# Finishing a mixture-of-experts layer on token rows: gates, residual and final norm moved into the group loop, stored by indirect DMA

**Profiler page.** The page is one execution under the profiler, slowest core; times in us unless marked ns, Lnnn a source line. Parts: engine busy times, 40 slices in busy tenths (PEclk is TensorE's granted clock), DMA queues, the critical chain, the costliest instruction groups (busy, mean ns, idle before and its releaser), DMA issues.

```text
span 646.4 us, 9206 instructions
## 1 busy us (share of the span) xinstructions
PE 607.9 (94%) x3498; PEld 428.3 (66%) x3498; DVE 320.1 (50%) x669; ACT 211.3 (33%) x408; POOL 22.9 (4%) x37
## 2 busy tenths in 40 slices
PE   2879999979999999999999999999999999999983
PEld 1577888868999999899988763444344444454342
DVE  1272369966867657264663734233433252233126
ACT  4282333115655445244431420222122212221122
POOL 1000024000000000000021100000000000000000
PEclk9979999979999999999999889999999999999988
DMA  8996888968009206445047929699999999999702
GB/s 331 387 345 232 286 317 285 310 194 232 2 1 269 67 2 186 141 131 195 1 131 268 382 69 363 255 330 410 421 410 379 407 420 411 391 392 417 284 3 97
DMA packets 84958, 164.09 MB, mean 254 GB/s; under 512 B 10404, under 2 KB 50744, under 8 KB 84920
## 3 DMA queue, kind: packets, MB, share of 16 engines
q1 hardware_dynamic: 82632, 162.49, 69.1%
q10 hardware_dynamic: 2288, 1.08, 0.6%
HBM read 161.46 MB, written 2.10 MB: 253 GB/s over the span
## 4 chain that ended last, share of the span: by engine, by line
PE 90%; DVE 4%; DMA 2%; ACT 2%; issue 2%; SPq 0%; ACTq 0%; DVEq 0%
PE ps L2037 18%; PE ps L1565 14%; PE ps L1567 13%; PE ps L1566 13%; PE ps L2062 9%; PE ps L1603 3%; PE ps L2019 1%; PE ps L2009 1%; PE ps L2010 1%; DMA raw<-w_mod 1%; DMA x_tok<-x_sample 1%; PE ps L1969 1%; PE ps L1912 1%; PE ps L2020 1%; PE ps L1683 1%
## 5 line engine op out<-in xcount | busy, mean ns | idle before, releaser
L1565 PE MATMUL ps<-h_hi,w_hi 128*128 128x384 f32 x288 | 100.7, 350 | 0.3 <-DVE w_lo L536 0.3
L1567 PE MATMUL ps<-h_hi,w_lo 128*128 128x384 f32 x288 | 97.4, 338 | 0.0
L1566 PE MATMUL ps<-h_lo,w_hi 128*128 128x384 f32 x288 | 97.2, 337 | 0.0
L536 DVE TENSOR_TENSOR w_lo<-raw,w_hi 128x1024 fp32r<-128x1024 f32 (+1 forms) x66 | 72.6, 1112 | 23.9 <-ACT w_hi L526 23.3
L2037 PE MATMUL ps<-raw,xp 128*64 128x512 f32 x320 | 73.9, 599 | 0.0
L526 ACT ACTIVATE w_hi<-raw 128x1024 fp32r<-128x1024 f32 (+1 forms) x66 | 61.6, 948 | 22.2 <-DMA raw<-w_in 19.8
L1565 PEld LDWEIGHTS ps<-h_hi,w_hi 128*128 128x128 f32 x288 | 54.1, 188 | 6.6 <-issue 4.9
L1566 PEld LDWEIGHTS ps<-h_lo,w_hi 128*128 128x128 f32 x288 | 54.1, 188 | 0.6 <-issue 0.5
L1567 PEld LDWEIGHTS ps<-h_hi,w_lo 128*128 128x128 f32 x288 | 54.1, 188 | 0.0
L2037 PEld LDWEIGHTS ps<-raw,xp 128*64 128x64 f32 x320 | 20.9, 136 | 37.8 <-issue 37.7
L1455 DVE SCALAR_TENSOR_TENSOR xT<-ps,modT,xT 128x128 f32<-128x128 f32 x80 | 28.0, 412 | 22.0 <-PE ps L2020 21.9
(11 more groups left out here) (360 smaller groups left out, 1090.0 us busy)
## 6 DMA issues: line engine op xcount, KB each, us to landing
raw<-w SPq DMA_DIRECT2D x80, 512.0 KB, 7.5
raw<-w_mod SPq DMA_DIRECT2D x24, 1024.0 KB, 7.2
raw_m<-w SPq DMA_DIRECT2D x16, 1024.0 KB, 9.1
raw<-w_in SPq DMA_DIRECT2D x28, 512.0 KB, 6.8
raw_o<-w SPq DMA_DIRECT2D x16, 512.0 KB, 11.2
raw<-w SPq DMA_DIRECT2D x8, 1024.0 KB, 15.3
raw<-w_in SPq DMA_DIRECT2D x7, 1024.0 KB, 9.1
raw<-w_out SPq DMA_DIRECT2D x4, 1024.0 KB, 6.4
```

The lines of the kernel that those rows point to most:

```text
L536: eng.tensor_tensor(cut_chunk(w_lo, kind, i % SPLIT), raw_chunk(kind, s % RING, part), cut_chunk(w_hi, kind, i % SPLIT).bitcast(F32), ALU. ...
L1565: pe.matmul(out, a_hi, b_hi, start=start, stop=False)
L1566: pe.matmul(out, a_hi, b_lo, start=False, stop=False)
L1567: return pe.matmul(out, a_lo, b_hi, start=False, stop=stop)
```

**Starting point.**

| what | value |
|---|---|
| time, median of 3 | 648.44 us (647.53 to 648.8) |
| profiled execution | 648.18 us, span 646.4 us |
| TensorE busy | 607.9 us (94%) |
| VectorE, ScalarE, GpSimd busy | 320.1, 211.3, 22.9 us |
| DMA | 164.09 MB, mean 254 GB/s |

**Task.**

```python
    x = x + mod[:, 2] * (merged @ w_out)
    h2 = rms_norm(x, norm2_g) * (1 + mod[:, 4]) + mod[:, 3]
    x = x + mod[:, 5] * hier_moe(h2, ...)      # top-1 of 4 groups, top-2 of 8 experts in the group
    ...
    y_prompt = rms_norm(xp, final_g)           # 128 x 1024
    y_sample = rms_norm(xs, final_g)           # 256 x 1024
```

**Modification.** The sums of a group stay on token rows. A group's residual rows are kept when it is gathered (`res_next`, moved by GpSimd to `res`), which is possible since the transposes before the experts now turn `xT` itself, and the scale row of each token's segment is multiplied on afterwards. Scale and gate rows come from a small DRAM scratch, written and read once, and are brought to each token's row by a matmul of depth 4 (`scale_rows`, `gate_rows`). Inside the next item VectorE multiplies the sums with the gate rows and adds `res`, ScalarE takes the squares and the root, VectorE applies norm and `final_g`, and GpSimd stores the rows with two indirect DMAs, one for each output, in which row numbers outside the output are skipped. `selT`, `put_back`, `add_back`, the final transposes and the three plain stores are gone. `moved` counts the groups whose store has landed and whose successor's rows are in place. The semaphores' declarations, the constants, the first group's halves and the branch for overfull experts are cut from the diff.

```diff
         w_lo = R.tile("w_lo", [P, SPLIT, CH], F32R)
         raw_m = Region(base + 4 * RING * SLOT, 8 * SLOT).tile("raw_m", [P, 2, SLOT])
         xp = Region(base + 4 * (RING + 2) * SLOT, 8 * SLOT).tile("xp", [P, KT, EPG * CAP])
+        x_at = R.at
         xT = R.tile("xT", [P, KT, N])
+        res = Region(x_at, 4 * D).tile("res", [P, D])
+        res_next = Region(x_at + 4 * D, 4 * D).tile("res_next", [P, D])
+        fg_b = Region(x_at + 8 * D, 4 * D).tile("fg_b", [P, D])
...
+            def store(done):
+                pool.indirect_dma_start(y_prompt[0], bass.IndirectOffsetOnAxis(ap=rows[:, 0:1], axis=0), hg[:], None,
+                                        bounds_check=NCTX - 1, oob_is_err=False).then_inc(done, 16)
+                pool.indirect_dma_start(y_sample[0], bass.IndirectOffsetOnAxis(ap=rows[:, 1:2], axis=0), hg[:], None,
+                                        bounds_check=NLAT - 1, oob_is_err=False).then_inc(done, 16)
+            def group(it, first=False, second=False):
+                pool.wait_ge(out_ready, it + 1)
+                pool.tensor_tensor(fin[:, 7:8], fin[:, 6:7], fin[:, 6:7], ALU.mult)
+                if not first:
+                    store(stored)
+                    pool.wait_ge(stored, it * 32)
+                pool.wait_ge(res_ready, it + 2)
+                pool.wait_ge(seg_ready, it + 1)
+                pool.tensor_tensor(seg[:], seg_next[:], ones[0:SG, :], ALU.mult)
+                if not second:
+                    pool.tensor_copy(res[:], res_next[:])
+                pool.tensor_scalar(rows[:], cmb[:, C_OUT:CX], -1.0, float(NLAT), ALU.mult, ALU.add).then_inc(moved, 1)
+
+            group(0, first=True)
+            for it in range(1, GROUPS):
+                group(it)
...
+            pool.wait_ge(y_fin, 5)
+            store(store_end)
+            pool.wait_ge(store_end, 32)
...
+                    act.wait_ge(scale_ready, 2)
+                    act.dma_start(sg_scratch.rearrange("v r (k p) -> p (v r) k", p=P),
+                                  sg_t[:].rearrange("p v h a k -> p (v h a) k").bitcast(F32),
+                                  allow_slow_non_contiguous=True).then_inc(sg_out, 16)
...
+            def seg_copy(nx, bank=7, at=SEG_COL):
+                act.wait_ge(seg_done, nx + 1)
+                act.activation(seg_next[:], ps[0:SG, bank, at:at + P], ACT.Copy).then_inc(seg_ready, 1)
             def cmb_copy(nx):
                 act.wait_ge(weighted, nx)
+                act.wait_ge(moved, nx + 1)
+                seg_copy(nx)
                 act.activation(cmb[:], ps[:, 7, 0:CX], ACT.Copy).then_inc(cmb_ready, 1)
-                act.wait_ge(cmb_ready, nx)
-                seg_part()
+            def scale_copy(nx):
+                act.wait_ge(scale_done, nx + 2)
+                act.wait_ge(moved, nx + 1)
+                act.activation(hg[:], ps[:, 6:8, :].rearrange("p a n -> p (a n)"), ACT.Copy).then_inc(scale_out, 1)
+            def res_copy(nx):
+                act.wait_ge(hg_full, 2 * nx + 3)
+                act.activation(res_next[:], ps[:, 6:8, :].rearrange("p a n -> p (a n)"), ACT.Copy).then_inc(res_ready, 1)
...
-                act.wait_ge(scattered, it * STEPS + 1)
-                act.activation(ys_hi[:], ps[:, 4:6, :].rearrange("p a n -> p (a n)"), ACT.Copy).then_inc(ys_hi_ready, 1)
+                act.wait_ge(gate_done, it + 1)
+                act.activation(hg[:], ps[:, 2:4, :].rearrange("p a n -> p (a n)"), ACT.Copy).then_inc(gate_out, 1)
...
+                act.wait_ge(res_full, it + 1)
+                act.activation(hg[:], res[:], ACT.Square, accum_out=fin[:, 0:1]).then_inc(out_std, 1)
+                act.wait_ge(out_std, 2 * it + 1)
+                act.activation(fin[:, 3:4], fin[:, 0:1], ACT.Sqrt, bias=eps_t[:, 0:1], scale=1.0 / D).then_inc(out_std, 1)
                 tanh_e(1)
                 y_high(0)
-                act.wait_ge(sel_turned, it + 1)
-                act.activation(selT[:], ps[:, 6, 0:N], ACT.Copy).then_inc(selT_ready, 1)
                 hd_copy(1)
                 if not last:
                     cmb_copy(it + 1)
                 tanh_e(2)
                 y_high(1)
                 if not last:
+                    scale_copy(it + 1)
+                hd_copy(2)
+                if not last:
+                    res_copy(it + 1)
...
+            act.wait_ge(y_last, 2)
+            act.activation(hg[:], ps[:, 0:2, :].rearrange("p a n -> p (a n)"), ACT.Copy).then_inc(y_hi_last, 1)
...
+            act.wait_ge(y_fin, 2)
+            act.activation(hg[:, 0:512], res[:, 0:512], ACT.Square, accum_out=fin[:, 0:1]).then_inc(y_hi_last, 1)
+            act.wait_ge(y_fin, 3)
+            link(act.activation(hg[:, 512:D], res[:, 512:D], ACT.Square, accum_out=fin[:, 1:2]))
+            act.wait_ge(y_fin, 4)
+            act.activation(fin[:, 3:4], fin[:, 1:2], ACT.Sqrt, bias=fin[:, 4:5], scale=1.0 / D).then_inc(y_hi_last, 1)
...
             def hg_scaled(nx, bank=6):
+                dve.wait_ge(scale_out, nx + 2)
                 dve.wait_ge(gathered, nx + 2)
-                dve.wait_ge(seg_shift, nx + 1)
                 dve.scalar_tensor_tensor(out=hg[:], in0=ps[:, bank:bank + 2, :].rearrange("p a n -> p (a n)"),
-                                         scalar=cmb[:, C_R:C_R + 1], in1=hg[:], op0=ALU.mult, op1=ALU.add).then_inc(hg_full, 1)
...
-                dve.wait_ge(ys_hi_ready, it + 1)
-                dve.tensor_tensor(ys_lo[:], ps[:, 4:6, :].rearrange("p a n -> p (a n)"), ys_hi[:].bitcast(F32),
-                                  ALU.subtract).then_inc(ys_ready, 1)
+                dve.wait_ge(scattered, it * STEPS + 1)
+                dve.wait_ge(gate_out, it + 1)
+                dve.wait_ge(moved, it + 1)
+                ys = ps[:, 4:6, :].rearrange("p a n -> p (a n)")
+                link_item(dve.tensor_tensor(ys, ys, hg[:], ALU.mult))
+                dve.tensor_tensor(res[:], ys, res[:], ALU.add).then_inc(res_full, 1)
                 hid_e(0)
-                for k in range(KT):
-                    add_back(k, 6 + k % 2, combined, it * KT + k + 1, added)
+                dve.wait_ge(out_std, 2 * it + 2)
+                link_item(dve.reciprocal(fin[:, 3:4], fin[:, 3:4]))
+                dve.wait_ge(fg_in, 16)
+                dve.scalar_tensor_tensor(out=hg[:], in0=res[:], scalar=fin[:, 3:4], in1=fg_b[:], op0=ALU.mult, op1=ALU.mult)\
+                    .then_inc(out_ready, 1)
                 hid_e(1)
                 y_low(0)
                 if not last:
-                    dve.wait_ge(sel_turned, it + 1)
                     select(it + 1)
                 hid_e(2)
+                dve.wait_ge(moved, it + 2)
                 if not last:
                     select_e(it + 1)
...
+                dve.wait_ge(dve_step, step - 1 + half)
+                dve.tensor_tensor(res[:, cols], ps[:, 4 + half, :], res[:, cols], ALU.add).then_inc(y_fin, 1)
+            dve.wait_ge(y_hi_last, 3)
+            dve.tensor_scalar(fin[:, 4:5], fin[:, 0:1], 1.0 / D, EPS, ALU.mult, ALU.add).then_inc(y_fin, 1)
+            dve.wait_ge(y_hi_last, 4)
+            link(dve.reciprocal(fin[:, 3:4], fin[:, 3:4]))
             dve.wait_ge(fg_in, 16)
-            out_banks = (0, 2, 4)
-            for t in range(NT):
-                dve.wait_ge(std_ready, t + 3)
-                link(dve.reciprocal(fin[:, 3 + t:4 + t], fin[:, 3 + t:4 + t]))
-                dve.scalar_tensor_tensor(out=out_tiles[t],
-                                         in0=ps[:, out_banks[t]:out_banks[t] + 2, :].rearrange("p a n -> p (a n)"),
-                                         scalar=fin[:, 3 + t:4 + t], in1=fg_b[:], op0=ALU.mult, op1=ALU.mult)\
-                    .then_inc(out_ready, 1)
+            dve.scalar_tensor_tensor(out=hg[:], in0=res[:], scalar=fin[:, 3:4], in1=fg_b[:], op0=ALU.mult, op1=ALU.mult)\
+                .then_inc(y_fin, 1)
...
-                return pe.transpose(ps[:, T_BANK[half][t], c:c + P], xs[:, k, P * t:P * t + P], ident[:])
+                return pe.transpose(ps[:, T_BANK[half][t], c:c + P], xT[:, k, P * t:P * t + P], ident[:])
...
+            def segments(bank=7, at=SEG_COL):
+                for t in range(NT):
+                    ins = pe.matmul(ps[0:SG, bank, at:at + P], seg_of[:, min(t, 1), :], sel[:, t, :], start=t == 0, stop=t == NT - 1)
+                ins.then_inc(seg_done, 1)
+            def scale_rows(nx):
+                pe.wait_ge(seg_ready, nx + 1)
+                pe.wait_ge(sel_e_ready, nx + 1)
+                for half in range(2):
+                    ins = pe.matmul(ps[:, 6 + half, :], seg_next[0:4, :], sg_rows[0:4, 512 * half:512 * half + 512],
+                                    start=True, stop=True)
+                ins.then_inc(scale_done, 1)
+            def gate_rows(bank):
+                for half in range(2):
+                    ins = pe.matmul(ps[:, bank + half, :], seg[G_ROW:SG, :], sg_rows[G_ROW:SG, 512 * half:512 * half + 512],
```

(132 more changed lines are left out.)

122 lines of the change are left out of this document (59 added, 63 removed).

**Forecast.** TensorE was taken to bound the kernel inside an item, with the weights' DMA close behind. 648.4 - 7.6 (items) - 6.5 (end) + 1.7 (ahead of the items) = 636 us, between 628 and 645.

**Effect.** New time over old: 0.9764, so faster.

The new kernel takes 633.33 us (median of 4 runs, 630.86 to 634.3) against 648.4 us: ratio 0.9764, 95% interval 0.9733 to 0.9794, so 15 us faster. The forecast was 636 us, between 628 and 645. The profiled execution took 633.81 us, its span 632.1 us.

What follows compares the result with a forecast made beforehand.

Steps and rivals of the forecast that it cites:

- 7.6 us from the items: In the four items: 13.6 us net from TensorE, less 3 us for the DMA's limit and 3 us for a new wait.
- That TensorE paces the items: Inside an item TensorE bounds the kernel: the same matmul comes 62.3 us later each item, with no wait for weights.
- The net size: TensorE work per item: about 4.6 us removed, about 1.2 us added, net 3.4 us, 13.6 us in four.
- The charge of 3 us for the new waits behind the stores: In the items: ScalarE may not copy the next group's marks before two indirect stores land; 3 us charged in all.
- The charge of 3 us for the DMA's limit: In the items: 25.2 MB at 418 GB/s keeps an item from falling much below 60.2 us for long; 3 us off.
- The loss ahead of the experts: Ahead of the items: one more VectorE pass for each half of the first group costs about 1.7 us.
- The ending: After the last scatter: old 17.7 us; new steps to about 634.3, then two indirect stores, about 5 us; 6.5 us less.
- The strongest way to the other side: Two items: indirect stores land 10 us late, ScalarE then TensorE wait, DMA's lead lost, 653 us; chance of slower 0.09.

**Why the prediction was right, and which of its steps were not.**

**The main cause is matmul time taken off TensorE inside the expert items, 9.9 of the 14.3 us between the two traces; the shorter ending gives 6.8 us, and the stage ahead of the experts takes 2.4 us back.** Sixteen such matmuls put back into each item cost 12.0 us. The forecast was 636 us, made of 7.6 us from the items, 6.5 us from the ending and 1.7 us lost ahead of them; 633.3 us was measured.

**That TensorE paces the items was right.** Sixteen matmuls of 384 columns put back into each item of the new kernel, writing banks that nobody reads, brought the time from 633.33 to 645.37 us; TensorE waited for weights nowhere in those items, and the stream fell to 335 to 362 GB/s in five of the 4 us stretches. The old kernel with the put_back matmuls and their additions left out took 633.61 us, and its four items lost 14.3 us. The net size was too large: 3.4 us an item was forecast, and the second and third item, 62.4 us on the mean before and 59.8 us after, gained 2.6 us, which makes 10.5 us in four and not 13.6 us. The same items take 58.5 us with put_back and its additions left out; with the 0.48 us of the turn of sel that makes 4.3 us removed, where 4.6 us was forecast: a gap of 1.11 us, the one that holds the hid_turn as well, had been taken for all four double steps of put_back, and the other three are 0.90 us. So the new gate, scale and segment matmuls and the waits around them cost 4.3 - 2.6 = 1.7 us an item, where 1.2 us had been charged. This is the term that was mis-sized most: its four matmuls of 512 columns had been priced at 0.23 us each, and the trace shows 0.66 us for each pair of them.

**The charge of 3 us for the new waits behind the stores was too high.** The forecast had ScalarE kept from the next group's marks until two indirect stores had landed. ScalarE did wait, 4.7 us in each of two items, since a store lands 6.8 to 7.5 us after its issue behind the weights. But TensorE had half a pair's up matmuls (3.6 us) to do before it wanted the marks, and lost 0.3 us in all. Without these stores the kernel took 631.32 us, 2.0 us less with intervals that overlap; item by item the two traces give 1.6 us to the stores, 0.8 us of it by way of the weights' stream. The step that failed is the place of the need: the wait was priced where ScalarE meets it, not where TensorE does.

**The charge of 3 us for the DMA's limit named a real limit and was too large for this trace.** The estimate was that an item cannot stay below 60.2 us for long. Items of 59.7 us ran, on the ring's lead. In the old kernel's trace the rate falls below 400 GB/s in nine of the 4 us stretches between 448 and 604 us, and in the new one's it never falls below 409: there the stream has no idle stretch left. The last weights land 17 to 18 us after an issue at 593 us in both kernels, but the old one used them at 620.2 us and the new one at 613.5 us: of a lead of about 10 us, 3 us are left there, and none at the pair before. At that third pair of the last item the profiled execution waited 0.8 us for weights; the one with the scratch store moved waited 1.4 us there, where an estimate from the landing of the up weights before them (2.10 MB at 415 GB/s, 5.05 us after 597.73 us) puts it; the one with the last store issued by SyncE waited 3.2 us in its last item. The Trainium skill, in "DMA: Bandwidth & Descriptors", section "Where 436 GB/s comes from", puts the ceiling of the fabric at 435 GB/s. The trace stays a little under it: the new kernel's 4 us stretches from 448 to 604 us stand between 409 and 424 GB/s at a share of 1.02 to 1.04.

**The loss ahead of the experts had the right sign and the wrong mechanism.** The forecast charged 1.7 us for a second VectorE pass over the first group's rows. The delay is there 200 us earlier. The new kernel's trace and four others with the early store, matched with the old one's matmul by matmul, show the shift grow by 1.6 to 1.7 us around 158 us, where VectorE now makes the scale and gate rows and ScalarE waits for them to issue their store. With that store issued later the shift grew by 0.59 us only, and the kernel took 630.98 us. ScalarE's wait stood ahead of a table load of 1.28 us that used to begin 4 us before the step that needed it; now the load began at 158.47 us, behind the wait, and that step right after it, at 159.76 us. Another 1.0 us of the 2.4 us is there before 60 us into the span, where the two programs are alike; an execution of a kernel built on the old one has it too, so it belongs to the execution and not to the change. What the second pass itself costs is not visible: from 366 us to the first item the shift falls by 0.6 us.

**The ending had the right path and nearly the right size, with a slip in its sum.** From the end of the last scatter to the end of the span the old kernel takes 17.7 us and the new one 11.2 us: 6.5 us less, as forecast (6.8 us counted from the last down matmul). But the forecast's own terms, a scaling that ends at 634.3 us and a store of 5 us, add up to 7.1 us less and not to the 6.5 us that it states. The chain of half-width steps, square, root and scaling was as laid out and took 5.2 us where 5.6 us was allowed. The store after it was given 5 us and took 6.0 us; issued by SyncE as plain stores it took 4.15 us, and plain from GpSimd 5.7 us, so about 1.6 us of it is GpSimd's queue.

**The strongest way to the other side did not come.** It needed stores that land 10 us later than wanted. They landed as they were wanted, within 0.2 us a time.

So the sum came out nearly right because errors met, which is luck: the two charges of 3 us were 4.9 us above the 0.3 and 0.8 us that the trace shows, and the net matmul time was 3 us too favourable.

**What to carry to other kernels.**

When one engine paces a loop, remove its work first, and price a new wait at the point where the pacing engine needs its result: a wait of 4.7 us on ScalarE cost TensorE 0.15 us. Look at the second stream before cutting further: here it had 10 us of lead at its end and the change used 7 us of it. How much of a further cut on TensorE would become waiting for weights, no run here shows; the old kernel without put_back, which stores nothing inside its items, ran the second and third in 58.5 us and waited 1.4 us for weights in the last one. A small wait-and-store put into an engine's queue is paid for by what stands behind it, a table load included (1.05 us here); put it where the queue has nothing pressing. Let a queue other than GpSimd's issue the last store: from SyncE the kernel ended 1.8 us sooner after its last scaling, and took 1.7 us less with intervals that overlap.

**What was not expected of the hardware.**

- A store of 32 KB kept the DMA engines busy for long. The scale and gate rows go out 4 bytes at a time: the store landed 24.6 us after its issue, the packets of its queue rose from 2,288 to 10,512, by 8,224, about one for each of its 8,192 elements, and the queue's share of the 16 engines' span from 0.6% to 4.7%. The Trainium skill, in "DMA: Bandwidth & Descriptors", section "Rules for kernel authors", says that a last dimension that isn't contiguous becomes one descriptor for each element, and the count agrees. Nothing waited for it here, since the rows were read back only 166 us after that issue.
- Two indirect stores of up to 128 rows take GpSimd 1.0 to 1.2 us each to issue, begin 0.8 us after the data is ready, and land in 2.6 and 3.2 us with idle DMA engines and in 6.8 to 7.5 us under the weights' load. Plain stores from GpSimd take 0.6 us each to issue, and yet the kernel ended only 0.2 us sooner after its last scaling.
- TensorE's clock moved the account by about a microsecond: in 384 to 388 us of the new kernel's trace the granted clock was 0.67 on the mean, partly at 1.2 and partly at 2.4 GHz, after a stretch from 373 to 383 us in which TensorE had packed the first group with gaps of 0.34 and 0.82 us; the first item took 1.3 us longer than in the execution of the kernel without stores in its items, where the low clock (0.57) stood in 380 to 384 us. At the end of the last item it worked the other way: after a wait of 2.0 us the last sixteen down matmuls took 5.35 us in the old kernel's trace (granted 0.68) and 4.55 us in the new one's (0.80), where traces with the full clock show 3.6 us; so 0.8 us of the last item's 2.8 us is the clock and not the change.
